# Weight pieces laid out in memory as two halves with 4096-byte rows

## What was changed

The host lays the weight pieces one behind the other in a flat array. A whole piece becomes two blocks of 128 rows of 4096 bytes (its left and right halves), the last piece four blocks of 128 rows of 2048 bytes; a narrower piece has rows at a pitch rounded up to 64 words, where it was 2048 words. The load of a whole piece is still one instruction, with both sides seen as (partition, half, 1024 words). The buffers, the order and the computation are as before.

```diff
+LINE = 64
+PITCH = [-(-words // LINE) * LINE for words in WORDS]
+PLACE = [0]
+for _n, (_kind, _) in enumerate(STREAM):
+    PLACE.append(PLACE[-1] + (0 if _kind == "x" else P * PITCH[_n]))
...
-                    nc.sync.dma_start(raw_of(n), stream[n][:, 0:WORDS[n]]).then_inc(loaded[SLOT[n]], 16)
+                    into = raw_of(n)
+                    if WORDS[n] == PIECE:
+                        into = into.rearrange("p (h w) -> p h w", h=2)
+                    nc.sync.dma_start(into, stream[n]).then_inc(loaded[SLOT[n]], 16)
                     continue
                 for b in BLOCK_ORDER:
                     cols = slice(b * SEQ, (b + 1) * SEQ)
-                    nc.sync.dma_start(raw_of(n)[:, cols], stream[n][:, cols]).then_inc(block_loaded[b], 16)
+                    nc.sync.dma_start(raw_of(n)[:, cols], stream[n][:, b, :]).then_inc(block_loaded[b], 16)
...
-        pieces[n, :, :part.shape[1]] = part
-    return pieces
+        to = stream[PLACE[n]:PLACE[n + 1]]
+        if n == LAST:
+            to.reshape(4, P, SEQ)[:] = part.reshape(P, 4, SEQ).transpose(1, 0, 2)
+        elif WORDS[n] == PIECE:
+            to.reshape(2, P, HALF)[:] = part.reshape(P, 2, HALF).transpose(1, 0, 2)
+        else:
+            to.reshape(P, PITCH[n])[:, 0:WORDS[n]] = part
+    return stream
...
-    stream = [ap["in_x"][i] if kind == "x" else ap["in_weights"][n - first] for n, (kind, i) in enumerate(STREAM)]
+    def piece(n):
+        kind, i = STREAM[n]
+        if kind == "x":
+            return ap["in_x"][i]
+        flat = ap["in_weights"][PLACE[n]:PLACE[n + 1]]
+        if n == LAST:
+            return flat.rearrange("(b p w) -> p b w", b=4, p=P)
+        if WORDS[n] == PIECE:
+            return flat.rearrange("(h p w) -> p h w", h=2, p=P)
+        return flat.rearrange("(p w) -> p w", p=P)[:, 0:WORDS[n]]
+
+    stream = [piece(n) for n in range(len(STREAM))]
```

More of the change, by code:

```diff
@@ L1676, in stream_of @@
     first = np.concatenate([a["cmp_k_w1"][0], a["cmp_v_w1"][0]])
-    pieces = np.zeros((len(STREAM), P, PIECE), np.float32)
+    stream = np.zeros(PLACE[-1], np.float32)
     for n, (kind, i) in enumerate(STREAM):
@@ L1719 @@
                             a["pool_w"][0].transpose(1, 0, 2).reshape(P, -1)], axis=1)
-    weights = stream_of(a)
-    shared = {"in_small": np.ascontiguousarray(small), "in_weights": weights[AT["cka", 0]:]}
+    shared = {"in_small": np.ascontiguousarray(small), "in_weights": stream_of(a)}
     shared["in_norms"] = np.concatenate([a[name][0].reshape(2, HALF) for name in ("ln1_g", "ln1_b", "ln2_g", "ln2_b")])
@@ L1736 @@
     out = nc.dram_tensor("out", (P, HALF), F32, kind="ExternalOutput").ap()
-    first = AT["cka", 0]
-    stream = [ap["in_x"][i] if kind == "x" else ap["in_weights"][n - first] for n, (kind, i) in enumerate(STREAM)]
+    def piece(n):
[9 more added lines that the diff above has]
+    stream = [piece(n) for n in range(len(STREAM))]
     build(nc, ap["in_x_own"], ap["in_tables"], ap["in_small"], stream, ap["in_norms"], out)
```

## The program it belongs to

```python
(u_pool, c_a, c_g, d_q, d_k, d_v, i_q, i_k, i_w,
 n_q, n_ck, n_cv, n_sk, n_sv, n_wk, n_wv, n_g) = jnp.split(x @ w_in[l], IN_OFFSETS, axis=-1)
...
mix = jnp.concatenate([y_pool, y_conv, y_dsa, y_nsa], axis=-1)
x = _layernorm(DN_ALPHA * x + mix @ w_out[l], ln1_g[l], ln1_b[l])
gate, up = jnp.split(x @ w_gate_up[l], 2, axis=-1)
x = _layernorm(DN_ALPHA * x + (jax.nn.silu(gate) * up) @ w_down[l], ln2_g[l], ln2_b[l])
```

## Where the time went without the edit

| | |
|---|---|
| median of 3 runs | 636.95 us |
| profiled execution, span of the slowest core (3) | 638.0 us |
| PE / DVE / ACT busy | 575.7 / 498.4 / 409.6 us |
| DMA packets, bytes | 29663, 201.61 MB |
| mean rate over the span | 316 GB/s |
| share of the weight queue's packets of the 16 engines' span | 93.4% |

### Profiler output for the unedited kernel

The page is one execution under the profiler, slowest core; times in us unless marked ns, Lnnn a source line. Parts: engine busy times, 40 slices in busy tenths (PEclk is TensorE's granted clock), DMA queues, the critical chain, the costliest instruction groups (busy, mean ns, idle before and its releaser), DMA issues.

```text
span 638.0 us, 6762 instructions; the slowest of 8 cores (628.9 to 638.0 us)
## 1 busy us (share of the span) xinstructions
PE 575.7 (90%) x2694; PEld 439.5 (69%) x2694; DVE 498.4 (78%) x418; ACT 409.6 (64%) x351; POOL 37.4 (6%) x28
## 2 busy tenths in 40 slices
PE   7899999999999999969999999999887978778794
PEld 6577776679987865747777777777655756556583
DVE  2666679869467796879797989898877777777796
ACT  3555745254368885767677878777666666666682
POOL 0000000023600015000000000000000000000000
PEclk9999999999999999999999999999999999999997
DMA  8999999996799999999999999999999999999970
GB/s 208 327 321 319 335 319 339 259 324 205 278 297 335 347 338 350 319 338 341 346 344 342 328 338 343 343 346 333 337 336 348 335 339 344 335 343 336 342 250 33
DMA packets 29663, 201.61 MB, mean 316 GB/s; under 512 B 3320, under 2 KB 3320, under 8 KB 7104
## 3 DMA queue, kind: packets, MB, share of 16 engines
q1 hardware_dynamic: 29232, 199.41, 93.4%
q0 software_dynamic: 400, 1.78, 0.8%
HBM read 200.65 MB, written 0.52 MB: 315 GB/s over the span
## 4 chain that ended last, share of the span: by engine, by line
PE 50%; DMA 24%; DVE 16%; ACT 6%; SPq 2%; issue 1%; DVEq 0%; ACTq 0%
DMA raw<-in_weights 11%; DMA raw_last<-in_weights 10%; ACT w_hi L1110 6%; DVE raw_low L503 5%; DVE raw_late_low L503 5%; PE psum L641 4%; PE psum L684 4%; PE psum L686 4%; PE psum L685 4%; PE psum L642 4%; DVE raw_last_low L503 4%; DMA raw_mix<-in_weights 3%; PE psum L604 3%; PE psum L605 3%; PE psum L606 3%; PE psum L704 2%
## 5 line engine op out<-in xcount | busy, mean ns | idle before, releaser
L1110 ACT CAST w_hi<-raw 128x2048 fp32r<-128x2048 f32 (+2 forms) x82 | 151.7, 1857 | 105.2 <-DMA raw<-in_weights 37.2
L503 DVE TENSOR_TENSOR raw_low<-raw,w_hi 128x2048 fp32r<-128x2048 f32 (+1 forms) x77 | 171.8, 2236 | 56.5 <-ACT w_hi L1110 56.1
L641 PE MATMUL psum<-w_hi,own 128*128 128x512 f32 x400 | 166.6, 416 | 37.3 <-DVE raw_low L503 14.7
L641 PEld LDWEIGHTS psum<-w_hi,own 128*128 128x128 f32 x400 | 75.5, 189 | 79.7 <-DVE raw_low L503 21.4
L503 DVE TENSOR_TENSOR raw_late_low<-raw_late,w_hi 128x2048 fp32r<-128x2048 f32 x47 | 107.8, 2298 | 16.6 <-ACT w_hi L1110 16.4
L1110 ACT CAST w_hi<-raw_late 128x2048 fp32r<-128x2048 f32 x47 | 89.5, 1908 | 27.5 <-DMA raw_late<-in_weights 16.1
L503 DVE TENSOR_TENSOR raw_last_low<-raw_last,w_hi 128x2048 fp32r<-128x2048 f32 x35 | 79.7, 2288 | 13.2 <-ACT w_hi L1110 13.1
L1110 ACT CAST w_hi<-raw_last 128x2048 fp32r<-128x2048 f32 x36 | 68.5, 1909 | 25.8 <-DMA raw_last<-in_weights 16.0
L684 PE MATMUL psum<-w_hi,hidden 128*128 128x512 f32 x176 | 70.6, 401 | 6.3 <-DVE raw_low L503 4.0
L642 PE MATMUL psum<-raw_low,own 128*128 128x512 f32 x188 | 73.7, 392 | 0.0
L686 PE MATMUL psum<-w_hi,hidden 128*128 128x512 f32 x176 | 68.6, 390 | 0.0
(11 more groups left out here) (251 smaller groups left out, 869.9 us busy)
## 6 DMA issues: line engine op xcount, KB each, us to landing
raw<-in_weights SPq DMA_DIRECT2D x85, 1024.0 KB, 20.6
raw_late<-in_weights SPq DMA_DIRECT2D x48, 1024.0 KB, 27.1
raw_last<-in_weights SPq DMA_DIRECT2D x38, 1024.0 KB, 29.4
raw<-in_x SPq DMA_DIRECT2D x6, 512.0 KB, 15.8
raw_spare<-in_weights SPq DMA_DIRECT2D x3, 1024.0 KB, 14.3
raw_early<-in_weights SPq DMA_DIRECT2D x3, 768.0 KB, 13.9
raw<-in_weights SPq DMA_DIRECT2D x3, 768.0 KB, 8.9
raw_early<-in_weights SPq DMA_DIRECT2D x2, 1024.0 KB, 10.0
```

The lines of the kernel that those rows point to most:

```text
L503: engine.tensor_tensor(lo, raw_of(n), hi.bitcast(F32), ALU.subtract).then_inc(done, 1)
L641: nc.tensor.matmul(psum[:, bank, :], own[:, k, :], hi[:, cols], start=k == 0, stop=False)
L1110: nc.scalar.copy(parts_of(at)[0], raw_of(at)).then_inc(hi_done, 1)
```

## A guess before measuring

The weight stream was taken to bound the kernel from about 200 to 600 us; 344 us x (rate before / rate after - 1), +-3.5 us, issue 0 and opening 0 to -1 us gave 636 us, range 622 to 647 (8 in 10).

## Timing with the edit

Slower: a run takes 1.1% more time than it did.

The changed kernel takes 643.93 us (median of 4 runs, 642.83 to 644.48) against 636.62 us before (median of 4 runs); the ratio is 1.0108, with a 95% interval of 1.0083 to 1.0134. It is slower by 1.1%. Some executions of every kernel have one die clocked lower and take some per cent longer; the ratios leave them out, the quoted medians and spans of several runs do not.

A forecast was written before the change was run, and what follows sets the result against it.

The forecast's parts named there:

- What bounds the kernel: From about 200 to 600 us the kernel waits for its weight stream, at 338 to 345 GB/s; neither PE nor a slow core sets the pace.
- A cost per row would hide behind the limit that all cores share: In the weight stream, a cost per row hardly shows beside the shared limit; rate within 1% of 339 GB/s, +-3.5 us.
- The strongest way to slower: Short rows cost the stream its rate: at 325 GB/s, 400 us grow by 16 us to 653; slower by over 2%: 0.10.
- the opening: Early stretch mixing 4096-byte and narrower rows, at 325 GB/s with busy engines; its term in the forecast was 0 to -1 us.
- The issue on SyncE would double and still hide: SyncE's issue of a piece, 0.33 us against 3.1 us for it to flow, hides even doubled; term 0.
- The packing would pay next to nothing: Narrow pieces close up their gaps, but are read only before about 200 us, where PE is busy for 48.0 of 48 us.
- its sum: For the weight stream, 344 us x (rate before / rate after - 1), +-3.5 us; issue 0; opening 0 to -1 us.

## Review

### Why the prediction was wrong

The kernel became slower by 1.1%, ratio 1.0108 (1.0083 to 1.0134), and the main cause is that its weights come in rows of 4096 bytes where they came in rows of 8192: the same bytes then flow at 333 GB/s instead of 339, in the stretch where this stream sets the pace. With rows of 4096 bytes whose halves lie close by in memory, and the narrow pieces packed, the kernel took 642.6 us against 637.11 us, ratio 1.0077; with the narrow pieces packed and the rows left at 8192 bytes it took 637.29 us, ratio 0.9987; and with rows of 2048 bytes 671.55 us against 644.7 us, ratio 1.0398.

**What bounds the kernel: right.** The prediction said that from about 200 to 600 us the stream sets the pace. The time did follow the rate. All cores fell from a mean of 339.0 to 333.1 GB/s between 256 and 600 us, and from 343.0 to 333.4 between 200 and 256 us. That is 344 x (339.0 / 333.1 - 1) = 6.1 us and 56 x (343.0 / 333.4 - 1) = 1.6 us, 7.7 us together, where the medians differ by 7.3 us.

**A cost per row would hide behind the limit that all cores share: wrong, and this is the step that failed.** The prediction took the equal rates on all eight cores for a shared limit beside which a cost per row would hardly show, and so kept the rate within 1% of 339 GB/s, with no row or run that priced it. The rate fell by 1.7%, on all eight cores together. The price per row comes from the rates, each a mean over the eight cores of one profiled execution from 256 to 600 us. The 16 engines together need 16 x 8192 / rate for a row's worth of 8192 bytes each. With the kernel before and the changed one that is 386.6 ns at 339.0 GB/s and 393.5 ns at 333.1: 6.8 ns for the one more row. With the narrow pieces packed it is 384.9 ns at 340.5 GB/s with one row and 392.6 ns at 333.9 GB/s with two near ones: 7.7 ns. On a second chip, where the kernel before took 644.7 us instead of 637.11, it is 390.2 ns at 335.9 GB/s (one row, four pieces in flight), 399.3 ns at 328.3 (two) and 418.6 ns at 313.1 (four): 9.1 ns for the first further row and 9.7 ns for each of the next two. (The one-row rate there is that of the limited queue, as the kernel before was not profiled on that chip; at an estimated 334.1 GB/s for it the first further row costs 7.0 ns.) So a price of some 7 to 10 ns per row fits all three sizes, and it need not be quite constant. The busy share could not have told this beforehand: it was 1.00 at 341 GB/s and at 312 GB/s alike. The rates show the price; they do not show where in the engine, its path or the memory it is paid.

The Trainium skill, "DMA: Bandwidth & Descriptors", section "Why small descriptors are slow (HBM only)", tells of a fixed overhead of about 3 cycles per packet beside one cycle per 32 bytes. As an estimate from that page and this overhead alone, 8192 bytes would cost 259 cycles as one packet, 262 as two and 268 as four, or 1.2% and 3.5% more. The direction and the growth agree with the runs here; the size does not, as the rates fell by a factor of 340.5 / 333.9 = 1.020 and 335.9 / 313.1 = 1.073, 2.0% and 7.3%, about twice as much, and the measurement decides.

**The strongest way to slower: right in kind, mis-sized.** It named short rows that cost the stream its rate, but priced it by the 325 GB/s of the opening, which gave 653 us, and gave it the smaller chance. Rows of 4096 bytes gave 333 GB/s, and 16 us became 7. The opening was a poor measure of row size: with narrow pieces packed and rows otherwise untouched, it ran at 336 to 338 GB/s from 8 to 56 us instead of 318 to 334.

**The issue on SyncE would double and still hide: right in effect, wrong in size.** The prediction took 0.33 us from one early issue. From 256 to 580 us the median issue into `raw` already took 1.3 us before and took 2.8 us after, while the shortest went only from 0.33 to 0.37 us: the rest is SyncE waiting at a full queue, which held about 7 pieces of these rows where about 10 had been in flight. With rows of 8192 bytes and a wait that allows only seven pieces in flight, the kernel took 636.05 us, ratio 0.9981 (0.9953 to 1.001), at 341 GB/s, and no issue of that stretch took more than 0.33 us: the shorter queue cost nothing.

**The packing would pay next to nothing: right.** It alone gave a ratio of 0.9987 (0.9956 to 1.0018). The reason given, that PE is busy for 48.0 of 48 us in the opening whatever the rate, agrees with the traces: PE was still busy for all of 32 to 80 us with the opening at the higher rate.

**The number.** The forecast was 636 us, and its sum allowed at most 3.5 us more than before; the kernel grew by 7.3 us. That 643.93 us lies within the stated 622 to 647 us is owed to the width of that range and not to the mechanism.

**Still open.** Halves 512 KB apart gave 1.0108 and 1.0099 in two measurements, halves close by 1.0077 in one; their intervals overlap, so a small cost of the distance is neither shown nor excluded. No run had rows of 4096 bytes in exactly the old order in memory; with the near halves the order still differs a little, so a cost of that order is not excluded either. Which part of the price belongs to the descriptor, to the packet or to the memory's own access was not separated.

### What to carry to other kernels

Where a stream of weights sets the time, do not take a cost per row for hidden, even at 4096 bytes: here halving the rows of 8192 bytes cost 1.1% of the kernel's time, and quartering them 4.0%. Take long contiguous rows (8192 bytes were the longest tried here), and price a split by the busy rate at two row sizes rather than by a stage that mixes other effects in. That all cores run at one rate does not show that such a cost hides under it: all eight fell together, from 338 to 340 GB/s to 332 to 334. A longer landing time or a longer issue is not a loss by itself; limit the pieces in flight at the old row size and see whether the rate moves.

### What was not expected of the hardware

- A further row costs some 7 to 10 ns, counted per engine at full load, about 2% of the 385 ns that 8192 bytes take.
- The smaller the rows, the fewer bytes SyncE's queue holds, though less than in proportion: landings of at most 38.5 us with rows of 8192 bytes, 27.3 us with 4096 and 20.6 us with 2048 (at 338, 333 and 312 GB/s some 12.4, 8.7 and 6.1 pieces at most, an estimate; that is about 1600, 2200 and 3100 rows, so it is no fixed count of rows either).
- Cutting the pieces in flight from about 10.5 to 7 left the rate where it was (341 GB/s against 339), and with 4 two executions (644.04 and 644.99 us) show the time of before, 644.7 us.
- With the packing alone all eight cores of the profiled execution had a PE clock of 0.90 or 0.91 from 256 to 600 us (core 4: PE busy for 319.07 of 344 us), and the DMA still moved 340 or 341 GB/s. That execution took 633.74 us, the shortest of its ten: the lower clock filled PE's idle time and cost nothing that shows.
